# A 32-slot form for the first unit of an expert, and the first pair's token copies moved beside the gather

## Chip, cores and metric

One core of a Trainium2 chip runs the whole kernel. The metric is the device time of one execution in microseconds (us).

## The reference, cut to what matters

A two-layer encoder trunk over 256 tokens of width 1024, all in float32: layer 0 with a gating MLP, a state-space part and a dense SwiGLU, layer 1 with latent attention and, last, a top-2-of-8 expert SwiGLU. The change is in that last part:

```
logits = h @ w_router                       # 256 x 8
top_val, top_idx = top_k(logits, 2); gates = softmax(top_val)
for every token and each of its two experts e:
    y += gate * ((silu(h @ w1[e]) * (h @ w3[e])) @ w2[e])      # w1, w3: 1024 x 3584, w2: 3584 x 1024
```

With the inputs of this case the reference's router gives experts 0 to 7 these numbers of tokens: 62, 66, 42, 43, 30, 45, 34, 190 (evaluated from the reference).

## The kernel before, in words

**Weights.** They are streamed through `ring`, seven slots of 128 x 4096 floats; an item fills a slot. SyncE issues all their transfers in one order (lines 402 to 419): first 55 items for the layers, then the experts' 168. An expert's inner width of 3584 is cut into 7 chunks of 512. A pair is one chunk of two neighbouring experts A and B and has six items: w1 and w3 of A in two halves of the contraction (slots 0 and 1), of B (2, 3), and w2 of A (4) and of B (5). The loop over pairs runs 28 times: for each of the 7 chunks the pairs of experts (0, 1), (2, 3), (4, 5), (6, 7). Slot 6 is free by then and holds the tokens of the current pair (`hg_now`). An item's transfer waits on `slot_used` of its slot. PE raises that at the first matmul of the item after: `up(side, s, h, freed)` and `down_half(..., freed)` name the slot that is freed, 5 at A's first half, 0 at its second, then 1, 2, 3, 4.

**Tokens.** Each expert's tokens are gathered into units of 64 slots (`SUB`), at least one per expert: `subs` is 1 plus one for each of 64, 128, 192 that its count exceeds. VectorE works out counts, units and places (lines 1199 to 1209), the one-hot matrices `pick` in two halves (units 0 to 7, then 8 to 14; lines 1210 to 1221), and the plan: for each of the 28 pairs one number with both experts' units and the running count of units done, and one with their first units (lines 1223 to 1235, `plan_ready`). PE gathers the tokens by matmul with `pick` (line 1785), 8 groups for each half, one bank each; ScalarE copies each to `hg` (line 778, `hg_act` counts to 16). Then PE multiplies `ones` with the diagonal matrices of slots and gates (line 1791, banks 0 and 1), which puts each token's slots and gates into `rows` (ScalarE, line 782), for the matrices `spread` that bring the results back.

**The loop of a pair** (lines 1798 to 1886 on PE). POOL copies each unit from `hg` to `hg_now` (line 483); for the first pair after `plan_ready` and all 16 copies (lines 499 to 503), then it clears `ye` (line 505). PE starts the loop after all copies of `hg`, both of `rows` and the plan (lines 1794 to 1797). It reads the pair's number into registers; every unit s from 0 to 3 has code of its own, entered by a branch on the number of units (`later_subs`). "Up": for a half h, 16 matmuls of a unit (4 of the contraction, w1 or w3, two column strips j of 64), each 256 columns; a float32 matmul is two matmul records and two weight loads. The two strips stand side by side in the array and take 64 slots each. ScalarE applies silu (line 790), VectorE multiplies (line 1257), PE turns the result (line 1844), ScalarE copies it (line 794). "Down": 8 matmuls of 512 columns, again two strips (line 1851), and VectorE adds to `ye` (line 1263). The order on PE: A first half, A second half, B first half of its first unit, A's turns, B's other units, B second half, down A with B's first turns in its middle, down B. Behind each of the first two pairs VectorE also builds seven `spread` matrices (lines 1284 to 1288).

## Time and profile before

| | us |
|---|---|
| median of 3 runs (1505.22 to 1505.94) | 1505.55 |
| the profiled execution | 1508.62 |
| its span, first to last instruction | 1506.9 |
| PE busy in it | 1401.5 (93%) |
| the 16 DMA engines' queue of weights, share of the span | 75.2% |
| mean granted TensorE clock | 0.974 |

The page of the profile gives busy time and instructions of each engine, then the span in 40 slices of 37.7 us: tenths of busy time, the granted clock, and the transfer rate. PE is TensorE's matmul, PEld its weight load, DVE VectorE, ACT ScalarE, POOL GpSimd, SP SyncE; L1813 is line 1813 of the kernel. The chain of waits follows the execution back from its last instruction, each time to what released it.

### The profile page before, as it was taken

What the parts mean: (1) busy time and instruction counts of PE and PEld (TensorE: products, weight loads), DVE (VectorE), ACT (ScalarE), POOL (GpSimd) and SP (SyncE); (2) the same over time, 40 slices, a digit from 0 to 9 for tenths busy, and PEclk for the clock granted to TensorE, in tenths of its full rate; (3) what the DMA queues carried; (4) which work ended last, traced back from release to release, by engine and by line L of the source; (5) the groups of instructions that cost most, each with busy time, mean ns of one, the idle gap of its engine ahead of it and who ended that gap; (6) DMA issues with size and microseconds to landing.
All of it is one profiled execution on the core that took longest, in us unless ns stands there. A gap on an engine that the chain in (4) does not pass through costs nothing.

```text
span 1506.9 us, 29174 instructions
## 1 busy us (share of the span) xinstructions
PE 1401.5 (93%) x11756; PEld 944.6 (63%) x11757; DVE 414.0 (27%) x784; ACT 303.5 (20%) x522; POOL 87.7 (6%) x117
## 2 busy tenths in 40 slices
PE   5989989999999987979999999999999999899996
PEld 4776779999986776535545554554555554555455
DVE  4986246555324323240110101101011011010102
ACT  5452144333121214100110111101010011011101
POOL 0141000000000002000000000000000000000000
PEclk9999999999999988989999999999999999999998
DMA  9445883443566034999899999999999999999940
GB/s 399 182 169 229 371 324 124 193 159 113 190 273 267 1 158 179 346 402 421 329 390 429 402 392 429 414 377 428 430 374 411 428 405 392 428 398 390 428 177 29
DMA packets 33118, 466.40 MB, mean 310 GB/s; under 512 B 3680, under 2 KB 3808, under 8 KB 4256
## 3 DMA queue, kind: packets, MB, share of 16 engines
q1 hardware_dynamic: 32832, 464.56, 75.2%
q8 instruction: 49, 0.80, 0.2%
q0 software_dynamic: 224, 0.93, 0.2%
q14 instruction: 13, 0.11, 0.0%
HBM read 464.43 MB, written 1.05 MB: 309 GB/s over the span
## 4 chain that ended last, share of the span: by engine, by line
PE 81%; DMA 9%; DVE 5%; ACT 2%; issue 2%; DVEq 0%; POOLq 0%; SPq 0%; POOL 0%; PEldq 0%; ACTq 0%
PE psum L1813 31%; PE psum L1851 15%; PE psum L1553 8%; DMA ring<-in_moe 8%; PE psum L1570 4%; PE psum L1521 3%; PE psum L1322 2%; PE psum L1844 2%; PE psum L1629 2%; PE psum L1603 1%; PE psum L1433 1%; PE psum L1894 1%; PE psum L1785 1%; PE psum L1446 1%; PE psum L1716 1%
## 5 line engine op out<-in xcount | busy, mean ns | idle before, releaser
L1813 PE MATMUL psum<-ring 128*64 128x256 f32 x4928 | 551.7, 383 | 24.6 <-DMA ring<-in_moe 21.3
L1813 PEld LDWEIGHTS psum<-ring 128*64 128x64 f32 x4928 | 355.5, 138 | 221.4 <-issue 26.2
L1257 DVE TENSOR_TENSOR arena<-arena,psum 128x256 f32<-128x256 f32 x77 | 32.5, 422 | 546.4 <-ACT arena L790 543.8
L790 ACT ACTIVATE arena<-psum 128x256 f32<-128x256 f32 x77 | 29.5, 384 | 575.3 <-PE psum L1813 575.3
L1263 DVE TENSOR_TENSOR arena<-arena,psum 128x512 f32 x77 | 53.0, 688 | 233.0 <-PE psum L1851 233.0
L1851 PE MATMUL psum<-ring,arena 128*64 128x512 f32 x448 | 107.1, 599 | 0.0
L1553 PE MATMUL psum<-sq_r,arena_r 128*128 128x256 f32 x352 | 100.2, 285 | 7.0 <-DVE h_r L1075 5.5
L1851 PE MATMUL psum<-ring,spread 128*64 128x512 f32 x448 | 101.4, 594 | 0.1
L1553 PE MATMUL psum<-h_r,arena_r 128*128 128x256 f32 x352 | 99.8, 283 | 0.0
L1553 PE MATMUL psum<-sq_r,ring_r 128*128 128x256 f32 x352 | 99.4, 282 | 0.0
L483 POOL COPY ring<-arena 128x512 f32 x77 | 46.2, 616 | 795.4 <-PE psum L1813 770.2
L1060 DVE TENSOR_TENSOR ring_r<-ring,arena_r 128x1024 fp32r<-128x1024 f32 x66 | 77.1, 1222 | 55.6 <-ACT arena_r L693 55.5
L693 ACT ACTIVATE arena_r<-ring 128x1024 fp32r<-128x1024 f32 x66 | 65.2, 1050 | 60.4 <-PE psum L1570 47.0
L1553 PEld LDWEIGHTS psum<-sq_r,arena_r 128*128 128x128 f32 x352 | 67.0, 190 | 8.1 <-issue 8.1
L1851 PEld LDWEIGHTS psum<-ring,spread 128*64 128x64 f32 x448 | 31.4, 137 | 61.8 <-issue 58.6
L1553 PEld LDWEIGHTS psum<-sq_r,ring_r 128*128 128x128 f32 x352 | 67.2, 191 | 0.0
L1553 PEld LDWEIGHTS psum<-h_r,arena_r 128*128 128x128 f32 x352 | 67.1, 191 | 0.0
L1570 PE MATMUL psum<-arena_r 128*128 128x256 f32 x352 | 63.8, 282 | 2.8 <-PE psum L1553 2.8
L1322 PE MATMUL psum<-ring,cs_rows 128*32 128x128 f32 x1536 | 52.5, 296 | 7.3 <-DMA ring<-in_pre 4.0
L1570 PEld LDWEIGHTS psum<-arena_r 128*128 128x128 f32 x352 | 54.1, 189 | 3.8 <-issue 3.8
L1851 PEld LDWEIGHTS psum<-ring,arena 128*64 128x64 f32 x448 | 29.7, 136 | 40.7 <-issue 36.7
L1322 PEld LDWEIGHTS psum<-ring,cs_rows 128*32 128x32 f32 x1536 | 45.9, 120 | 13.1 <-issue 8.1
(303 smaller groups left out, 1334.6 us busy)
## 6 DMA issues: line engine op xcount, KB each, us to landing
ring<-in_moe SPq DMA_DIRECT2D x168, 2048.0 KB, 12.9
ring<-in_pre SPq DMA_DIRECT2D x48, 2048.0 KB, 12.0
ring<-in_pre SPq DMA_DIRECT2D x5, 1024.0 KB, 5.3
ring<-in_pre SPq DMA_DIRECT2D x1, 1536.0 KB, 12.2
arena<-in_pa SPq DMA_DIRECT2D x1, 1154.0 KB, 5.5
x<-in_x SPq DMA_DIRECT2D x1, 1024.0 KB, 7.5
out<-h SPq DMA_DIRECT2D x1, 1024.0 KB, 3.9
ring<-in_pre SPq DMA_DIRECT2D x1, 768.0 KB, 9.4
```

Source lines behind the costliest of these rows:

```text
L483: eng.tensor_copy(hg_now[:, side, s], hg[:, bass.ds(unit_at(start, s), 1)].rearrange("p a b c -> p (a b) c"))\
L693: eng.activation(hi_piece(f, n), w, ACT.Copy).then_inc(whi_ready, 1)
L1060: eng.tensor_tensor(ffn_piece(f, n, ring_r)[1], w, hi_piece(f, n).bitcast(F32), ALU.subtract).then_inc(wlo_ready, 1)
L1257: eng.tensor_tensor(act_e[:, s, :], act_e[:, s, :], bank[UP_BANK[side][s]][:, 256:512], ALU.mult)\
L1263: eng.tensor_tensor(own_y, own_y, bank[DOWN_BANK[side][s]], ALU.add).then_inc(e_added, 1)
L1322: ins = eng.matmul(ada_bank(a)[32 * j:32 * j + 32, 0:P], cs_rows[:, k, :], w[:, k, j * P:(j + 1) * P], start=k == 0, stop=k == KD - 1, til ...
L1521: ins = eng.matmul(bank[banks[m // 2]][:, (m % 2) * T:(m % 2) * T + T], w[:, k, m * P:(m + 1) * P], src[:, k, :], start=k == 0, stop=k == ...
L1553: ins = eng.matmul(bank[f % 4][:, o:o + T], w[:, k, :], v[:, k, :], start=k == 0 and j == 0, stop=k == KD - 1 and j == 2)
L1570: ins = eng.matmul(bank[4 + m // 2][:, (m % 2) * T:(m % 2) * T + T], w[:, m * P:(m + 1) * P], v[:, f % 4, :], start=f == 0 and m % 2 == 0 ...
L1629: ins = eng.matmul(bank[job % 4][:, i * T:(i + 1) * T], w[:, k, col + i * P:col + (i + 1) * P], z[:, src0 + k, :], start=k == 0, stop=k == ...
L1813: ins = eng.matmul(out[64 * j:64 * j + 64, 256 * which:256 * which + 256], hg_now[:, side, s, 4 * h + k, :], w[:, k, which, 256 * j:256 * ...
L1851: ins = eng.matmul(bank[DOWN_BANK[side][s]][64 * j:64 * j + 64, :], act_t[side][s][:, (t % 2) * P + (t // 2) * 64:(t % 2) * P + (t // 2) * ...
```

## The change

It gives the first unit of an expert a form of 32 slots. An expert has it (`small`) where its count exceeds as many of 32, 96, 160, 224 as of 64, 128, 192, 256, that is where all but the first 32 of its tokens fill their units of 64, or where it has at most 32. Tokens from the 33rd on then move 32 slots up. In the small form `up_small` puts four column strips of 32 side by side, one for each quarter of the chunk's 512 (128 columns of w1 and 128 of w3 each), so a half has again 16 matmuls of 256 columns; `down_small` has 8 matmuls of 512 columns in four strips, two of which hold partial sums of the same slots, which the matrices `spread` add up (`unit_of` gets 32 less in the upper halves). Weights are laid out anew for both forms, in the same number of bytes. PE chooses with If/Else around the first unit, at seven places of a pair.

Apart from that, POOL copies the first pair's units after the first 8 copies of `hg` instead of all 16, and clears `ye` after all 16; the matmul of line 1791 writes banks 4 and 5 after 14 copies instead of banks 0 and 1 after 10; and PE begins the loop without waiting for `rows` and for the last copies of `hg`.

```diff
@@ -82,7 +82,8 @@
-N_D = _cols(COLS_D, [("router", 64), ("slot", UNITS * SUB), ("tri", P), ("unit", UNITS), ("chunk", F_CHUNKS)])
+N_D = _cols(COLS_D, [("router", 64), ("slot", UNITS * SUB), ("tri", P), ("unit", UNITS), ("chunk", F_CHUNKS), ("edge", 8), ("index", UNITS),
+                      ("half", 1)])
...
@@ -337,10 +344,14 @@
+        def code_of(eng, b):
+
+            return eng.value_load(plan_int[0:1, 0, bass.ds(b, 1)], min_val=1, max_val=256 * UNITS * F_CHUNKS)
+
         def pair_of(eng, b):
 
-            code = eng.value_load(plan_int[0:1, 0, bass.ds(b, 1)], min_val=1, max_val=64 * UNITS * F_CHUNKS)
-            n_a, n_b, base = code & 7, (code >> 3) & 7, code >> 6
+            code = code_of(eng, b)
+            n_a, n_b, base = code & 7, (code >> 4) & 7, code >> 8
             return n_a, n_b, base, base + n_a
...
@@ -367,6 +378,13 @@
+        def by_tile(v):
+            return v.rearrange("p (q n) -> p q n", q=2)
+
+        def up_part(side, s, which):
+
+            return bank[UP_BANK[side][s]].rearrange("p (q c n) -> p q c n", q=2, c=2)[:, :, which, :]
...
@@ -497,11 +514,13 @@
                 eng.wait_ge(plan_ready, 1)
+                eng.wait_ge(hg_act, KD)
+                of = pair_of(eng, 0)
+                start_a, start_b = starts_of(eng, 0)
+                all_subs(eng, of[0], lambda s: fetch(0, s, start_a))
+                all_subs(eng, of[1], lambda s: fetch(1, s, start_b))
+                eng.wait_ge(rows_mm, 1)
                 eng.wait_ge(hg_act, 2 * KD)
-                fetch_a(0, None)
-                of = pair_of(eng, 0)
-                fetch_b(0, of)
-                eng.wait_ge(rows_mm, 1)
                 eng.memset(ye[:, 0:13, :], 0.0).then_inc(ye_zero, 1)
                 fetch_a(1, of[3])
                 with eng.Fori(1, PAIRS - 1) as b:
@@ -779,7 +798,7 @@
                 eng.wait_ge(rows_mm, 1)
                 for i in range(2):
-                    eng.activation(rows[:, 2 * i:2 * i + 2, :], bank[i].rearrange("p (a b) -> p a b", a=2), ACT.Copy)\
+                    eng.activation(rows[:, 2 * i:2 * i + 2, :], bank[4 + i].rearrange("p (a b) -> p a b", a=2), ACT.Copy)\
...
@@ -787,7 +806,7 @@
-                        eng.activation(act_e[:, s, :], bank[UP_BANK[side][s]][:, 0:256], ACT.Silu).then_inc(e_silu, 1)
+                        eng.activation(by_tile(act_e[:, s, :]), up_part(side, s, 0), ACT.Silu).then_inc(e_silu, 1)
...
@@ -1191,19 +1210,23 @@
-                eng.memset(subs, 1.0)
                 eng.memset(ends[:, 0:1], 0.0)
-                eng.tensor_copy(unit_of, unit_no)
 
                 eng.wait_ge(pos_mm, 1)
                 link(eng.tensor_copy(cnt, bank[5][:, 16:24]))
-                for sub in range(1, SUBS):
-                    link(eng.tensor_scalar(over, cnt, float(SUB * sub), None, ALU.is_gt))
-                    link(eng.tensor_tensor(subs, subs, over, ALU.add))
+                b_edge = [P, E_N, 8]
+                link(eng.tensor_tensor(over.rearrange("p a b c -> p a (b c)"), cnt.unsqueeze(2).to_broadcast(b_edge),
+                                       edge.unsqueeze(1).to_broadcast(b_edge), ALU.is_gt))
+                link(eng.tensor_reduce(counted, over, AX.X, ALU.add))
+                link(eng.tensor_scalar(subs, counted[:, :, 0], 1.0, None, ALU.add))
+                link(eng.tensor_tensor(small, subs, counted[:, :, 1], ALU.subtract))
                 link(eng.tensor_tensor_scan(ends[:, 1:E_N + 1], kp("step"), subs, 0.0, ALU.mult, ALU.add))
                 starts = ends[:, 0:E_N]
                 link(eng.scalar_tensor_tensor(place, starts.unsqueeze(1).to_broadcast(b3), float(SUB),
                                               bank[5][:, 0:16].rearrange("p (a b) -> p a b", a=TT), ALU.mult, ALU.add))
+                link(eng.scalar_tensor_tensor(moved, bank[5][:, 0:16].rearrange("p (a b) -> p a b", a=TT), float(SUB // 2),
+                                              small.unsqueeze(1).to_broadcast(b3), ALU.is_ge, ALU.mult))
+                link(eng.scalar_tensor_tensor(place, moved, float(SUB // 2), place, ALU.mult, ALU.add))
...
@@ -1220,12 +1243,13 @@
-                two = subs.rearrange("p (a b) -> p b a", b=2)
+                link(eng.scalar_tensor_tensor(coded, small, 8.0, subs, ALU.mult, ALU.add))
+                two = coded.rearrange("p (a b) -> p b a", b=2)
...
-                link(eng.scalar_tensor_tensor(quad[:, 0, :], two[:, 1, :], 8.0, two[:, 0, :], ALU.mult, ALU.add))
-                link(eng.scalar_tensor_tensor(quad[:, 0, :], at[:, 0, :], 64.0, quad[:, 0, :], ALU.mult, ALU.add))
+                link(eng.scalar_tensor_tensor(quad[:, 0, :], two[:, 1, :], 16.0, two[:, 0, :], ALU.mult, ALU.add))
+                link(eng.scalar_tensor_tensor(quad[:, 0, :], at[:, 0, :], 256.0, quad[:, 0, :], ALU.mult, ALU.add))
...
@@ -1233,6 +1257,13 @@
+                b_head = [P, UNITS, E_N]
+                link(eng.tensor_tensor(headed, index.unsqueeze(2).to_broadcast(b_head), starts.unsqueeze(1).to_broadcast(b_head),
+                                       ALU.is_equal))
+                link(eng.tensor_tensor(headed, headed, small.unsqueeze(1).to_broadcast(b_head), ALU.mult))
+                link(eng.tensor_reduce(is_head, headed, AX.X, ALU.add))
+                link(eng.scalar_tensor_tensor(unit_of, is_head, half_no, unit_no, ALU.mult, ALU.add))
...
@@ -1786,45 +1817,69 @@
...
                 eng.wait_ge(rows_ready, 1)
-                eng.wait_ge(hg_act, KD + 2)
+                eng.wait_ge(hg_act, KD + 6)
                 for i in range(2):
-                    ins = eng.matmul(bank[i], ones[:, :], diag[:, 2 * i:2 * i + 2].rearrange("p a b c -> p (a b c)"),
+                    ins = eng.matmul(bank[4 + i], ones[:, :], diag[:, 2 * i:2 * i + 2].rearrange("p a b c -> p (a b c)"),
                                      start=True, stop=True)
                 ins.then_inc(rows_mm, 1)
-                eng.wait_ge(hg_act, 2 * KD)
-                eng.wait_ge(rows_act, 2)
                 eng.wait_ge(plan_ready, 1)
                 eng.sem_inc(e_up, 1)
                 with eng.Fori(0, PAIRS) as b:
-                    n_a, n_b, base_a, base_b = pair_of(eng, b)
+                    code = code_of(eng, b)
+                    n_a, small_a, n_b, small_b, base_a = code & 7, code & 8, (code >> 4) & 7, code & 128, code >> 8
+                    base_b = base_a + n_a
+
                     def landed(m):
                         eng.wait_ge(item_in[m], b * 16 + 16 * (USES[m] + 1))
 
                     def up(side, s, h, freed):
 
                         m = 2 * side + h
-                        if s == 0:
-                            landed(m)
-                        w = ring[:, m, :].rearrange("p (k c n) -> p k c n", k=4, c=2)
+                        w = ring[:, m, :].rearrange("p (k q n) -> p k q n", k=4, q=4)
                         out = bank[UP_BANK[side][s]]
                         for k in range(4):
-                            for which in range(2):
+                            for q in range(2):
                                 for j in range(2):
-                                    ins = eng.matmul(out[64 * j:64 * j + 64, 256 * which:256 * which + 256],
-                                                     hg_now[:, side, s, 4 * h + k, :], w[:, k, which, 256 * j:256 * j + 256],
-                                                     start=h == 0 and k == 0 and which == 0, stop=h == 1 and k == 3,
+                                    ins = eng.matmul(out[64 * j:64 * j + 64, 256 * q:256 * q + 256],
+                                                     hg_now[:, side, s, 4 * h + k, :], w[:, k, 2 * j + q, :],
+                                                     start=h == 0 and k == 0 and q == 0, stop=h == 1 and k == 3,
                                                      tile_position=(0, 64 * j), skip_group_check=True)
-                                    if s == 0 and k == 0 and which == 0 and j == 0:
+                                    if s == 0 and k == 0 and q == 0 and j == 0:
                                         ins.then_inc(slot_used[freed], 1)
                         if h == 1:
                             ins.then_inc(e_up, 1)
+
+                    def up_small(side, h, freed):
+
+                        m = 2 * side + h
+                        w = ring[:, m, :].rearrange("p (k q n) -> p k q n", k=4, q=4)
+                        for k in range(4):
+                            for q in range(4):
+                                ins = eng.matmul(bank[UP_BANK[side][0]][32 * q:32 * q + 32, 0:256],
+                                                 hg_now[:, side, 0, 4 * h + k, 0:32], w[:, k, q, :],
+                                                 start=h == 0 and k == 0, stop=h == 1 and k == 3,
+                                                 tile_position=(0, 32 * q), skip_group_check=True)
+                                if k == 0 and q == 0:
+                                    ins.then_inc(slot_used[freed], 1)
+                        if h == 1:
+                            ins.then_inc(e_up, 1)
+
+                    def head_up(side, h, freed, small):
+                        landed(2 * side + h)
+                        with eng.If(small > 0):
+                            up_small(side, h, freed)
+                        with eng.Else():
+                            up(side, 0, h, freed)
 
                     def up_a(s, h):
                         if h == 0:
                             eng.wait_ge(hg_ready, base_a + (s + 1))
                             if s == 0:
                                 eng.wait_ge(e_act, base_a + 1)
-                        up(0, s, h, 0 if h else 5)
+                        if s == 0:
+                            head_up(0, h, 0 if h else 5, small_a)
+                        else:
+                            up(0, s, h, None)
 
                     def up_b(s, h):
                         if h == 0:
@@ -1833,7 +1888,10 @@
                                 eng.wait_ge(e_act, base_a + ((n_a & 4) + 1))
                             else:
                                 eng.wait_ge(e_act, base_b + 1)
-                        up(1, s, h, 2 if h else 1)
+                        if s == 0:
+                            head_up(1, h, 2 if h else 1, small_b)
+                        else:
+                            up(1, s, h, None)
                         if s == 0 and h == 0:
                             eng.wait_ge(e_added, base_a + 1)
                             all_subs(eng, n_a, lambda r: turn(0, base_a, r))
@@ -1856,26 +1914,50 @@
...
+                    def down_small(side, ts, freed=()):
+
+                        w = ring[:, 4 + side, :].rearrange("p (k n) -> p k n", k=4)
+                        for t in ts:
+                            for j in range(2):
+                                at = 64 * j + 32 * (t // 2)
+                                ins = eng.matmul(bank[DOWN_BANK[side][0]][at:at + 32, :], act_t[side][0][:, 32 * t:32 * t + 32],
+                                                 w[:, t, 512 * j:512 * j + 512], start=t % 2 == 0, stop=t % 2 == 1,
+                                                 tile_position=(0, at))
+                                if t == 0 and j < len(freed):
+                                    ins.then_inc(slot_used[freed[j]], 1)
+                        return ins
+
                     def down_a(s):
                         eng.wait_ge(e_copied, base_a + (s + 1))
-                        if s == 0:
-                            eng.wait_ge(e_added, base_a + 1)
-                            landed(4)
-                        elif s >= 2:
-                            eng.wait_ge(e_added, base_a + s)
-                        down_half(0, s, (0, 1), () if s else (3,))
-                        if s == 0:
-                            turn(1, base_b, 0)
-                            later_subs(eng, n_b, lambda r: turn(1, base_b, r), 1, 2)
-                        down_half(0, s, (2, 3)).then_inc(e_down, 1)
+                        if s:
+                            if s >= 2:
+                                eng.wait_ge(e_added, base_a + s)
+                            down_half(0, s, (0, 1, 2, 3)).then_inc(e_down, 1)
+                            return
+                        eng.wait_ge(e_added, base_a + 1)
+                        landed(4)
+                        with eng.If(small_a > 0):
+                            down_small(0, (0, 2), (3,))
+                        with eng.Else():
+                            down_half(0, 0, (0, 1), (3,))
+                        turn(1, base_b, 0)
+                        later_subs(eng, n_b, lambda r: turn(1, base_b, r), 1, 2)
+                        with eng.If(small_a > 0):
+                            down_small(0, (1, 3)).then_inc(e_down, 1)
+                        with eng.Else():
+                            down_half(0, 0, (2, 3)).then_inc(e_down, 1)
 
                     def down_b(s):
                         eng.wait_ge(e_copied, base_b + (s + 1))
-                        if s == 0:
-                            landed(5)
-                        else:
+                        if s:
                             eng.wait_ge(e_added, base_b + s)
-                        down_half(1, s, (0, 1, 2, 3), () if s else (4,)).then_inc(e_down, 1)
+                            down_half(1, s, (0, 1, 2, 3)).then_inc(e_down, 1)
+                            return
+                        landed(5)
+                        with eng.If(small_b > 0):
+                            down_small(1, (0, 2, 1, 3), (4,)).then_inc(e_down, 1)
+                        with eng.Else():
+                            down_half(1, 0, (0, 1, 2, 3), (4,)).then_inc(e_down, 1)
 
...
-    put(pd, COLS_D, "chunk", np.arange(F_CHUNKS, dtype=f)[None, :] * 64)
+    put(pd, COLS_D, "chunk", np.arange(F_CHUNKS, dtype=f)[None, :] * 256)
+    put(pd, COLS_D, "edge", np.array([64, 128, 192, 256, 32, 96, 160, 224], f)[None, :])
+    put(pd, COLS_D, "index", np.arange(UNITS, dtype=f)[None, :])
+    put(pd, COLS_D, "half", np.where(np.arange(P) % SUB >= SUB // 2, -float(SUB // 2), 0.0)[:, None])
...
@@ -2034,7 +2119,8 @@
-                moe[c, e // 2, 2 * (e % 2) + hf] = both[4 * hf:4 * hf + 4].transpose(2, 0, 1, 3).reshape(P, -1)
+                moe[c, e // 2, 2 * (e % 2) + hf] = both[4 * hf:4 * hf + 4].reshape(4, 2, P, 4, P)\
+                    .transpose(2, 0, 3, 1, 4).reshape(P, -1)
```

## Rows read from the trace of the kernel before

**Rows 1.** The page, its parts 1 to 3.

```profile
PE 1401.5 (93%) x11756; PEld 944.6 (63%) x11757; DVE 414.0 (27%) x784; ACT 303.5 (20%) x522; POOL 87.7 (6%) x117
...
GB/s 399 182 169 229 371 324 124 193 159 113 190 273 267 1 158 179 346 402 421 329 390 429 402 392 429 414 377 428 430 374 411 428 405 392 428 398 390 428 177 29
...
q8 instruction: 49, 0.80, 0.2%
```

**Rows 2.** The chain in order of time, 732 to 1471 us: start, us, what.

```profile
732.24 10.36 PE psum L1813 x96
...
855.21 10.36 PE psum L1813 x96
...
887.49 10.36 PE psum L1813 x96
...
920.81 20.77 DMA ring<-in_moe
...
978.17 10.36 PE psum L1813 x96
...
1460.79 10.47 PE psum L1851 x48
```

**Rows 3.** Timeline at the start of the loop, PE, ACT and POOL: start, us, engine.

```profile
592.79 1.88 PE L1791 MATMUL psum<-sq,ones 128*128 128x512 f32 x4
597.38 12.27 PE L1813 MATMUL psum<-ring 128*64 128x256 f32 x96 [2.71 <-issue]
...
594.71 1.08 ACT L782 ACTIVATE arena<-psum 128x512 f32<-128x512 f32 x2 [1.17 <-PE psum L1791]
...
595.24 0.61 POOL L483 COPY ring<-arena 128x512 f32 x1 [23.80 <-issue]
```

**Rows 4.** Timeline of PE in P3: in brackets the idle time before.

```profile
936.72 3.67 PE L1813 MATMUL psum<-ring 128*64 128x256 f32 x32 [1.22 <-DMA ring<-in_moe]
```

**Rows 5.** Windows, a stretch of 4 us: last columns clock, DMA share, GB/s.

```profile
855.00:859.00 4.00, 4.00 (x40) 2.66 (x38) 0.69 (x1) 0.00 (x0) 0.00 (x0) 1.00 0.63 180
```

**Rows 6.** Line 419, one issue each at 732.8, 888.1 and 1348.9: issue to landing.

```profile
DMA to landing us min/median/max: 7.8/7.8/7.8
...
DMA to landing us min/median/max: 9.4/9.4/9.4
...
DMA to landing us min/median/max: 7.5/7.5/7.5
```

**Rows 7.** Groups of instructions, line 1322: busy us, mean ns.

```profile
L1322 PE MATMUL psum<-ring,cs_rows 128*32 128x128 f32 x1536 | 52.5, 296 | 7.3 <-DMA ring<-in_pre 4.0 <-DVE mod L851 2.1 <-PE psum L1716 0.5
```

**Rows 8.** Timeline of PE in the second pair.

```profile
645.79 0.69 PE L1844 MATMUL psum<-keep,arena 128*128 128x128 f32 x2 [3.87 <-DVE arena L1257]
646.62 6.46 PE L1813 MATMUL psum<-ring 128*64 128x256 f32 x32
```

**Rows 9.** Timeline of DVE in the plan, and of PE at the gather.

```profile
572.54 0.17 DVE L1201 TENSOR_SCALAR arena<-arena 128x8 f32<-128x8 f32 x1
...
577.49 15.46 PE L1785 MATMUL psum<-arena_r 128*128 128x512 f32 x64 [4.92 <-DVE arena_r L1216]
```

**Rows 10.** DMA queues up to 597.3 and from there to 632; windows to 597.3.

```profile
q8 instruction: 41, 0.67, 0.5%
...
q8 instruction: 6, 0.10, 1.1%
...
0.00:597.30 597.30, 535.36 (x5250) 468.10 (x5251) 297.76 (x565) 207.02 (x335) 36.59 (x41) 0.95 0.53 210
```

**Rows 11.** Line 415, three issues at 549.6 to 550.5; DMA queues, 557 to 568.

```profile
DMA to landing us min/median/max: 7.5/12.1/17.7
...
q8 instruction: 1, 0.02, 0.6%
```

**Rows 12.** Windows in the second pair and in a P3.

```profile
640.00:650.00 10.00, 5.99 (x36) 3.30 (x34) 3.31 (x8) 0.38 (x1) 0.00 (x0) 0.77 0.96 401
931.00:946.00 15.00, 11.64 (x102) 7.50 (x104) 1.11 (x2) 0.59 (x2) 0.61 (x1) 1.00 1.01 428
```

17 lines of the change are left out of this document (11 added, 6 removed).

## The prediction

> **What bounds the kernel now.** I read the page first [rows 1]: PE is busy for 93% of the span, and from the middle on the transfers run near 430 GB/s in some slices and near 375 to 400 in others. So two things are near their limit in the expert loop, and the question is which wait ends last. The chain in order of time [rows 2] gives the beat. The loop runs seven chunks of four pairs, P0 to P3. P0 begins at 732.24, 855.21 and 978.17: 122.96 us per chunk. The sixth of these chunks ends with the loop at 1471.26, so six take 739.0; the first took 134.9 (597.38 [rows 3] to 732.24). In each steady chunk the chain leaves PE once, for a transfer that lands at 941.58. The PE timeline [rows 4] shows it: in P3 PE waits 1.2 us for an item. One item is 2048 KB, at 430 GB/s 4.88 us; I use 4.89 as the spacing of items. The windows of 4 us [rows 5] show the other half: while PE goes from P3 to P0 the transfers fall to 180 GB/s, as no slot is free. PE and DMA starve each other in turn.
>
> I call the six items of a pair A0, A1, B0, B1 (up weights, in halves), AD, BD (down). Each item's first matmul frees the item before it. The 122.96 can be rebuilt: P0 takes 32.28 (855.21 to 887.49); P1's first matmul frees the slot of P1's own BD, 0.6 later it is issued, and lands 9.4 later [rows 6]; nine transfers more (44.0) bring P3's B0; from its landing to the next P0 PE has 36.6 of work without a wait (941.58 to 978.17). Sum 122.9.
>
> **The small units.** The router's counts make 11 units per chunk. The first unit is small where the count's last, partly filled 64 holds at most 32: expert 1 (66) in P0 and expert 4 (30) in P2, two of 11. A half unit of "up" is 32 matmul records in 3.45 us (96 in 10.36 [rows 2]), a "down" 3.49 (48 in 10.47). The small form keeps the number of instructions and puts four 32-wide strips abreast where two of 64 stood, so it should take half: 1.73 per half unit. The kernel has four strips abreast in L1322: 1536 records of 128 columns in 52.5 us [rows 7], 34 ns each, so 68 ns for 256 columns and 2.2 us for 32. That is the upper bound, and 1.73 the lower; I take 1.73, as the two strips of the group itself run abreast without loss and L1322 has shorter matmuls to hide its weight loads. A small unit saves 4.1 to 5.2 us, I take 5.2: P0 becomes 27.1, P2 16.5 of work.
>
> **Steady chunks.** The route above becomes 117.8 (P0 shorter by 5.2). All 24 transfers back to back give 117.4. A third route now is longest: P0's first matmul frees its own BD (0.6), this lands 7.5 to 9.9 later (six times, first 7.8, last 7.5, mean 8.3 [rows 6]), 15 transfers (73.4) bring P3's B0, and 36.6 remain, as P3 has no small unit: 118.9, between 118.1 and 120.5. With P0 at 27.1, P1's B1 is freed 18.5 into the chunk and due at 29.6, its AD at 22.9 and due at 34.5: over 10 us ahead, so the dips of [rows 5] after P0 should go. Six chunks: 739.0 less 713.4 = 25.6 saved, of 62 us that PE no longer has to work: P2's 5.2 only makes PE wait for items earlier, from P2's B0 on.
>
> **First chunk.** There PE waits at the turns of P1 and P2 for VectorE (3.87 us at 645.79 [rows 8]), which builds seven gate matrices behind each of the first two pairs. P0 saves 5.2. In P2 the turn still waits for VectorE, so what "up" saves is waited away, and only "down" saves 1.7. Together 6.9.
>
> **Start of the loop.** Before, the matmuls of L1791 end at 594.67, ScalarE copies their result until 595.79, and PE's first loop matmul is at 597.38 [rows 3], 1.6 later: loop set-up and the load of the pair's code, done behind the wait. POOL copies the first unit at 595.24, because it waits for all 16 copies of ScalarE. After the change POOL's three copies sit beside the second half of the gather, and PE's set-up runs while L1791 is in the array. L1791 itself writes banks 4 and 5 and waits for six copies of the second half, which are out before PE's gather ends. So PE starts between 594.7 and 596.3; I take 595.3, a gain of 2.1 (1.1 to 2.7). POOL's memset of ye, moved behind one more wait, is over 20 us early for its reader.
>
> **VectorE's plan.** Between the counts and the place of each token, six dependent operations of 0.17 us are replaced by six, one of them on 64 elements; PE waits for this chain [rows 9]. Cost 0 to 0.5, I take 0.1. One more ahead of the plan and four behind it delay the gate rows by about 1 us, beside the gather, behind which alone PE reads them. The two-piece reads of silu and product, the wider table and the changed weight order leave counts and bytes nearly as they are and lie beside matmuls; in P2 the turn of B now has 0.9 us of "down" as cover where 1.7 stood, and if that is short it falls where PE waits for items anyway.
>
> **PE's program.** This is the cost that speaks against the change. Every unit's code is written out, and seven If/Else per pair add small forms: 4 halves of 64 instructions and 4 "down" groups, 64 in all, together 320 on top of 1312. The DMA view shows what PE's program costs [rows 10]: 41 instruction packets of 16 KB by 597.3 us for 10,501 matmuls and loads, so 256 instructions each, and six more until 632. The page counts 49 in all [rows 1], so two are left for all the rest. The loop (about 5.4 packets with its branches) is thus held after its first pass. The new one is 6.7 packets. It starts at about 41.6 (10,501 and some 160 branches and waits, by 256), so it touches eight packets where the old one touched seven, and no row shows whether eight and one fetched ahead stay. What a fetch costs others: of three items issued together the last landed 17.7 after its issue while one packet was fetched [rows 11], so the three came 11.0 from first to last where 9.8 is two spacings: 1.2 for one fetch. The lower bound is nothing, if it falls in slack. My sum takes the loop as held: cost 0. The Trainium skill, "Runtime: NRT & Kernel Launch", section "Instruction fetch mechanics", says PE's instruction memory is 128 KiB, 2048 instructions refilled in 16 KiB blocks, and that a taken branch to code outside the window waits for a fetch. By the page, the old loop with one block ahead fills those eight blocks exactly, and the new loop needs a ninth.
>
> **Sum.** 25.6 + 6.9 + 2.1 - 0.1 = 34.5; I give back 2 for waits in P2 that may lower the clock for a moment: 32.5. Against the profiled execution (span 1506.9, its time 1508.62) that is 1476.1; it ran 3.07 above the median of 1505.55, so the forecast is **1473**. With the bounds (118.1 to 120.5 per chunk, first chunk and start 4.5 to 9.6, clock) 1465 to 1484.
>
> **Rivals.**
> 1. *The loop is fetched again, all of it* (slower). Eight packets per pair put 20 on the 15 transfers of the longest route. At 0.6 each, the middle of the bounds, that is 12 per chunk, 84 over seven, so 1557; at 1.2 it is 1640. It is slower than before from 0.24 us a fetch. For it: the new loop touches more blocks than any row shows to be held, and code that runs in a circle one block too large may lose each block before its turn. Against: in the trace nothing of a loop was ever fetched twice. Chance 0.20.
> 2. *Two blocks change places* at each jump back. Five fetches on the route, 3 per chunk, 21 in all: 1494. Chance 0.16.
> 3. *The clock falls in P2.* PE will wait up to 2.8 us between items there. After a wait of 3.87 the granted clock of 640 to 650 is 0.77, a mean over full and half speed (2.4 and 1.2 GHz), and a half unit takes 6.46, 3.0 too long [rows 8, 12]; through waits of 1.2 in P3 it stays 1.00. Three microseconds on six chunks: 1491. Chance 0.08.
> 4. *Nothing gained:* the chip's counts make no small unit, or the strips don't run abreast. Then 1504. Chance 0.05. Should only one of the two be small, P0's unit alone gives nearly all.
>
> **The numbers.** The forecast has 0.46; 0.05 is left for what I don't see. A measurement of this kernel tells 0.2%, 3 us, from no change. Faster by more: forecast, rivals 2 and 3, and a little: 0.72. Same: 0.06. Slower: 0.22. The range 1464 to 1509 takes in the forecast, rivals 2 to 4.
>
> **What would show it.** Right: P0 starts 118 to 121 apart; transfers at 420 to 430 GB/s through P0 and P1 and one dip at most; waits on ring items from P2's B0 to P3's B0; P0 in 27.1; first loop matmul near 595.3; seven instruction packets in the first pass and none later. Wrong: instruction packets in every pair, P0 starts over 123 apart, a granted clock under 1 in P2, small groups over 2.2 us, or dips in GB/s that stay.

## The result and the profile after

The changed kernel takes **1883.67 us** (median of 4 runs, 1880.4 to 1894.5), the kernel before 1505.38 beside it (4 runs, 1504.02 to 1505.94): a ratio of 1.2527, interval 1.2473 to 1.2581. It is 378 us slower where 32 us faster were forecast. The profiled execution has a span of 1879.0.

The page of the changed kernel, lines of its parts 1 to 5:

```profile
PE 1449.8 (77%) x11756; PEld 944.4 (50%) x11757; DVE 414.3 (22%) x787; ACT 303.6 (16%) x522; POOL 88.3 (5%) x117
...
PEclk9999999999988878987988798789888987888789
...
GB/s 364 147 192 384 255 135 214 123 237 274 75 129 231 272 289 298 321 300 280 251 272 295 279 258 285 302 312 239 301 299 295 251 283 280 291 251 292 300 131 24
...
q8 instruction: 286, 4.69, 1.0%
...
PE 74%; issue 20%; DVE 3%; ACT 2%; DMA 0%; SPq 0%; POOL 0%; DVEq 0%; PEldq 0%; ACTq 0%; POOLq 0%
...
L1843 PE MATMUL psum<-ring 128*64 128x256 f32 x4032 | 537.0, 431 | 267.4 <-issue 261.5
...
L1858 PE MATMUL psum<-ring 128*32 128x256 f32 x896 | 83.8, 501 | 78.6 <-issue 76.6
```

Against [rows 1]: the matmul count is the same, 11756, yet the share of PE falls from 93 to 77%. It is not the transfers that took its place: they fall from around 400 GB/s in the loop to some 230 to 320, and in the chain of waits DMA stands at 0%. What took it is "issue", time in which PE waits for nothing that the trace shows, at 20% of the chain. The one count that changed with it is the instruction queue: 286 packets of 16 KB where [rows 1] has 49. The last two lines say where PE stands: at the "up" matmuls, plain (261.5) and small (76.6).

One steady pair without a small unit, P1 from 802.4 to 844.2, by the DMA view and the timeline of PE:

```profile
GB/s 110 63 0 16 0 204 188 392 455 408 361 235 267 392 423 455 376 251 376 376 455 345 110 0 16 0 219 188 392 439 408 408 220 408 392 439 439 361 345 439
...
q8 instruction: 9, 0.15, 1.5%
```

```profile
805.86 10.04 PE L1843 MATMUL psum<-ring 128*64 128x256 f32 x64 [7.12 <-issue]
816.63 3.67 PE L1843 MATMUL psum<-ring 128*64 128x256 f32 x32 [0.73 <-issue]
820.23 0.44 PE L1902 MATMUL psum<-keep,arena 128*128 128x128 f32 x2
827.63 5.95 PE L1843 MATMUL psum<-ring 128*64 128x256 f32 x32 [6.96 <-issue]
```

Nine packets arrive in one pair, though every pair runs through the same loop. PE stands 7.12 us behind the jump back and 6.96 before the second half; towards the end of each stand the transfers stop (GB/s 0 to 16), since no slot comes free while PE stands. The pair takes 41.8 us. Over the loop it is nine packets a pair from the second pair on (237 more in all than before), but for one, the first P0 after the first chunk, with two packets and 33.1 us. The clock adds its share: after standing, the 32 half-unit matmuls at 827.63 take 5.95 where 3.67 is the time at 816.63.

How much is standing and how much is clock, by a window over the loop of the changed kernel, and the same of the version held in the end (experiment e10, below):

```profile
850.00:1800.00 950.00, 671.11 (x4675) 345.08 (x4676) 63.25 (x114) 69.66 (x135) 35.37 (x59) 0.84 0.74 281
```

```profile
725.20:1390.80 665.60, 647.38 (x5090) 341.55 (x5088) 68.82 (x125) 75.71 (x147) 37.84 (x63) 1.00 1.00 422
```

Columns: window and its length; busy us of PE, its weight load, VectorE, ScalarE, POOL; clock, DMA share, GB/s. 5090 matmul records take 647.4 us at clock 1.00, so 4675 would take 594.6; they take 671.1, 76.5 more, at 0.84. The rest of the 950, 278.9, is idle, 262 us more than the 17 that the other has for so many records. e10 has one small unit per chunk where the changed kernel has two, so here is also the window of e5 (below), the changed kernel itself with its loop held:

```profile
850.00:1320.00 470.00, 440.79 (x3584) 232.84 (x3582) 47.42 (x87) 51.74 (x102) 26.30 (x44) 0.99 1.00 423
```

By this one 4675 records would take 575 us with 38 us idle, so the matmuls take 96 longer and the idle time is 241 more. By either window about three quarters of the loss is PE standing and one quarter the lower clock.

The other steps of the change do show. The start, by the timeline:

```profile
591.79 1.88 PE L1822 MATMUL psum<-sq,ones 128*128 128x512 f32 x4
593.60 7.13 PE L1843 MATMUL psum<-ring 128*64 128x256 f32 x64
600.65 1.93 PE L1858 MATMUL psum<-ring 128*32 128x256 f32 x32
602.52 0.44 PE L1902 MATMUL psum<-keep,arena 128*128 128x128 f32 x2
```

The loop's first matmul follows the last of the gather with no gap, 1.81 after its start where [rows 3] has 4.59: 2.8 gained. And the small half unit takes 1.87 from start to next instruction where a plain one takes 3.45 to 3.60: the four strips run abreast.

### The profile page after: what moved, and what is told of

The parts are those of the page before. It is cut to its first block, busy times and chain, and to the rows that moved or that the text cites. A ratio compares the mean times of both kernels' runs of the same rounds, so it can differ in the third digit from the quotient of the medians.

```text
span 1879.0 us, 29471 instructions
## 1 busy us (share of the span) xinstructions
PE 1449.8 (77%) x11756; PEld 944.4 (50%) x11757; DVE 414.3 (22%) x787; ACT 303.6 (16%) x522; POOL 88.3 (5%) x117
## 4 chain that ended last, share of the span: by engine, by line
PE 74%; issue 20%; DVE 3%; ACT 2%; DMA 0%; SPq 0%; POOL 0%; DVEq 0%; PEldq 0%; ACTq 0%; POOLq 0%
PE psum L1843 29%; PE psum L1909 12%; PE psum L1584 7%; PE psum L1858 4%; PE psum L1601 3%; PE psum L1552 2%; PE psum L1353 2%; PE psum L1923 1%; PE psum L1902 1%; PE psum L1660 1%; PE psum L1634 1%; PE psum L1464 1%; PE psum L1976 1%; PE psum L1816 1%; PE psum L1477 1%
## 5 line engine op out<-in xcount | busy, mean ns | idle before, releaser
L1843 PE MATMUL psum<-ring 128*64 128x256 f32 x4032 | 537.0, 431 | 267.4 <-issue 261.5
L1843 PEld LDWEIGHTS psum<-ring 128*64 128x64 f32 x4032 | 336.7, 157 | 472.7 <-issue 376.1
L1858 PE MATMUL psum<-ring 128*32 128x256 f32 x896 | 83.8, 501 | 78.6 <-issue 76.6
L1858 PEld LDWEIGHTS psum<-ring 128*32 128x32 f32 x896 | 35.0, 136 | 126.8 <-issue 119.5
L1909 PE MATMUL psum<-ring,spread 128*64 128x512 f32 x336 | 76.6, 598 | 6.7 <-issue 6.7
L1909 PE MATMUL psum<-ring,arena 128*64 128x512 f32 x336 | 80.4, 598 | 0.0
L1909 PE MATMUL psum<-ring,cs_rows 128*64 128x512 f32 x224 | 50.8, 595 | 0.0
```

What stands on the lines that cost most here:

```text
L1843: ins = eng.matmul(out[64 * j:64 * j + 64, 256 * q:256 * q + 256], hg_now[:, side, s, 4 * h + k, :], w[:, k, 2 * j + q, :], start=h == 0 a ...
L1858: ins = eng.matmul(bank[UP_BANK[side][0]][32 * q:32 * q + 32, 0:256], hg_now[:, side, 0, 4 * h + k, 0:32], w[:, k, q, :], start=h == 0 and ...
L1909: ins = eng.matmul(bank[DOWN_BANK[side][s]][64 * j:64 * j + 64, :], act_t[side][s][:, (t % 2) * P + (t // 2) * 64:(t % 2) * P + (t // 2) * ...
```

## Experiments

My theory after the result: PE's memory for instructions holds eight blocks of 256 instructions. A loop that touches seven stays, with one fetched ahead; one that touches eight loses each block before its turn. Rivals: the small form itself (its branches, its strips) makes PE stand, or the new start does. The place of the loop is counted in the compiled program, in blocks of 256 from PE's first instruction: before it runs from 41.62 to 47.02 (1381 instructions), after from 41.62 to 48.33 (1717).

| | loop in blocks | q8 packets | us (runs) | ratio to before, interval |
|---|---|---|---|---|
| changed kernel | 41.62 to 48.33 | 286 | 1883.67 (4) | 1.2527, 1.2473 to 1.2581 |
| e1: + 129 early | 42.13 to 48.83 | 294 | 1995.74 (4) | 1.3243, 1.321 to 1.3277 |
| e2: + 215 early | 42.46 to 49.17 | 294 | 1931.17 (2) | 1.2811, 1.2775 to 1.2847 |
| e3: before + 336 never run | 41.63 to 48.34 | 293 | 2016.12 (2) | 1.3375, 1.3327 to 1.3423 |
| e4: before + start alone | as before | 49 | 1502.64 (10) | 0.9972, 0.996 to 0.9984 |
| e5: + 65 early | 41.88 to 48.58 | 50 | 1485.52 (4) | 0.9852, 0.9814 to 0.989 |
| e8: e3 + 65 early | 41.88 to 48.59 | 50 | 1513.5 (7) | 1.0042, 1.0025 to 1.0059 |
| e6: B small, + 65 early | 41.88 to 47.92 | 50 | 1484.53 (4) | 0.9844, 0.981 to 0.9878 |
| e7: A small, + 65 early | 41.88 to 47.93 | 50 | 1508.12 (10) | 1.0009, 0.9989 to 1.0029 |
| e9: + 65 late | 41.87 to 48.58 | 50 | 1483.47 (4) | 0.9859, 0.9839 to 0.9879 |
| **e10: B small, no padding** | 41.62 to 47.67 | 49 | **1477.52** (5) | 0.9818, 0.9798 to 0.9837 |
| e12: B small, + 65 late | 41.87 to 47.93 | 50 | 1484.08 (4) | 0.986, 0.9841 to 0.9879 |
| e11: before + 65 early | 41.88 to 47.27 | 49 | 1512.43 (6) | 1.0056, 1.0035 to 1.0077 |

Beside e1 to e4 the kernel before took 1506.74 (13 runs), beside e5 to e8 1506.89 (18), beside e9 to e12 1504.82 (11).

**e1, e2: the place of the loop moved by padding.** Semaphore increments at PE's start, 129 and 215 of them, move all that follows by half a block and by 0.84:

```
         @block.tensor
         def _(eng):
+            for _pad in range(129):
+                eng.sem_inc(spare, 1)
```

> The changed kernel with 129 semaphore increments ahead of PE's first matmul, where PE waits for the first items anyway; nothing else differs. They shift the loop, 1717 instructions or 6.71 packets long, so that by the count of the program it lies in packets 42.1 to 48.8 and touches seven, as the loop before does, not eight. Theory F (the loop's code no longer stays held and every pair fetches it again, 237 packets in the changed kernel, and PE stands at each): no instruction packets in the steady loop and the time forecast for a held loop, 1465 to 1495 us. Rival S (the small forms and their branches are themselves slow): 1884 as the changed kernel. Rival D (the fetched packets hold up the weights' transfers): as F.

> The same with 215 increments: the loop lies in packets 42.5 to 49.2 and touches eight again. Theory F: slow again, 1800 to 1950 us, some 8 instruction packets per pair. Rival S: 1884. If it is as fast as the run with 129, the number of packets touched isn't what decides, and the padding itself did something.

Both stay slow, with nine packets in each steady pair; e2 lies in the range expected for it. The increments do not all fit into PE's first wait, as the expectation for e1 has it. PE's first matmul in e1 and in e2, by the timeline (it is at 10.21 in the changed kernel):

```profile
20.70 5.93 PE L1345 MATMUL psum<-sq,ones 128*128 128x256 f32 x16 [20.70 <-issue]
34.03 6.33 PE L1345 MATMUL psum<-sq,ones 128*128 128x256 f32 x16 [34.03 <-issue]
```

So PE begins 10 and 24 us later, and 86 increments more take 13.3 us, 0.155 each. Of the 112 us that e1 takes over the changed kernel this is a tenth; the rest stays open, as its packets are nearly as many (294 for 286). The expectation for e1 missed: by the compiled program's own count its loop touches seven blocks, 42 to 48. Either the theory was wrong or the count was off by instructions that run ahead of the kernel's own program, which the compiled file doesn't show. e5 tests that.

**e3: long code in the kernel before.** 336 instructions that never run, at the end of the loop, behind a test that is never true:

```
                     all_subs(eng, n_b, down_b)
+                    with eng.If(n_a > 6):
+                        for _dead in range(336):
+                            eng.sem_inc(spare, 1)
```

> The kernel before with 336 semaphore increments at the end of the pair's loop in a branch that is never taken (a pair would need seven units): the loop is as long as the changed kernel's and touches eight packets, with no small form and no other part of the change. Theory F: as slow as the change made it, or nearly, 1800 to 1900 us. Rival S: 1505 plus 28 jumps, under 1515.

This has neither small form nor new start, and is the slowest of all. Its page:

```profile
q8 instruction: 293, 4.80, 1.0%
...
PE 71%; issue 22%; DVE 2%; ACT 1%; POOLq 0%; POOL 0%; DVEq 0%; ACTq 0%
```

So 336 instructions that nobody executes cost 509 us; 2016 lies above the 1800 to 1900 expected. Neither rival is needed: the length of the loop in memory is enough. The small form and the new start cost nothing of the kind themselves, as e5 shows below. With 293 - 49 = 244 packets more it is 2.1 us for each.

**e4: the start alone,** on the kernel before: POOL's copies of the first pair, banks 4 and 5 for the row matmuls, and PE without its two waits. Two cuts of the edit:

```
                 eng.wait_ge(plan_ready, 1)
+                eng.wait_ge(hg_act, KD)
+                of = pair_of(eng, 0)
+                start_a, start_b = starts_of(eng, 0)
+                all_subs(eng, of[0], lambda s: fetch(0, s, start_a))
+                all_subs(eng, of[1], lambda s: fetch(1, s, start_b))
+                eng.wait_ge(rows_mm, 1)
                 eng.wait_ge(hg_act, 2 * KD)
-                fetch_a(0, None)
-                of = pair_of(eng, 0)
-                fetch_b(0, of)
-                eng.wait_ge(rows_mm, 1)
...
-                eng.wait_ge(hg_act, KD + 2)
+                eng.wait_ge(hg_act, KD + 6)
                 for i in range(2):
-                    ins = eng.matmul(bank[i], ones[:, :], diag[:, 2 * i:2 * i + 2].rearrange("p a b c -> p (a b c)"),
+                    ins = eng.matmul(bank[4 + i], ones[:, :], diag[:, 2 * i:2 * i + 2].rearrange("p a b c -> p (a b c)"),
                                      start=True, stop=True)
                 ins.then_inc(rows_mm, 1)
-                eng.wait_ge(hg_act, 2 * KD)
-                eng.wait_ge(rows_act, 2)
                 eng.wait_ge(plan_ready, 1)
```

> The kernel before with only the start of the loop from the change (POOL's first copies after 8 copies of ScalarE, the matmul of gate rows in banks 4 and 5, PE without the two waits). First loop matmul at about 595.3 where it was 597.38; 2.1 us faster (1.1 to 2.7), 1503.3, by every theory; PE's loop stays in seven packets.

```profile
592.89 1.88 PE L1792 MATMUL psum<-sq,ones 128*128 128x512 f32 x4
594.70 5.62 PE L1812 MATMUL psum<-ring 128*64 128x256 f32 x50
```

PE's timeline: no gap, 1.81 from start to start where [rows 3] has 4.59. That is 2.8; the ratio gives 4.2 (2.4 to 6.0), which holds the 2.8 and lies a little above the 2.1 forecast.

**e5, e8: the loop moved to seven blocks.** 65 increments at PE's start, otherwise e5 is the changed kernel and e8 is e3.

> The changed kernel with 65 increments ahead of PE's first matmul. The run with 129 had nine instruction packets in every pair, so its loop cannot have touched seven: what is loaded ahead of the kernel's own first instruction must shift it, by 43 to 97 instructions if eight held packets is the limit and one is fetched ahead (43 at least, or the run with 129 would have touched seven; 97 at most, or the kernel before would touch eight). Theory F then says that with 65 the loop (1717 instructions) touches seven: no instruction packets in the steady loop and 1465 to 1495 us. Theory L (it is the length that decides, between 1380 and 1717 instructions, wherever the loop lies): nine packets per pair again, 1880 to 2000 us.

> The kernel before with the 336 instructions that never run, and 65 increments ahead. Theory F: touches seven, held, 1505 to 1515 us where it was 2016 without the 65. Theory L: still about 2000.

A stretch of e5, 762.2 to 783.0, most of it P1, by the DMA view; there is no row for the instruction queue, and none in the window from 666 to 1445 either:

```profile
GB/s 441 441 441 441 347 378 410 473 473 441 441 410 378 410 473 473 441 410 410 315 504 441 473 473 378 410 347 473 473 441 473 410 347 410 473 473 441 441 410 315
...
q1 hardware_dynamic: 605, 8.86, 100.3%
```

65 instructions that do nothing take 398 us off the changed kernel and 503 off e3; no code was shortened. The same 1717 instructions of loop are held at one place and fetched in every pair at another. It also fits e1. The loop runs behind a shift s, from what lies ahead of the compiled program, which no run shows by itself. If seven blocks are held and eight are not, three rows bound it: e5 (41.88 to 48.58) is held, so it touches 42 to 48, and s is under 0.42; e1 (42.13 to 48.83) is not, so s is over 0.17; and e10 below (41.62 to 47.67) is held, so s is under 0.33. With s between 0.17 and 0.33, 43 to 84 instructions, all thirteen rows of the table obey this one rule (at most seven touched is held, eight is not), and so does the kernel before (seven blocks); the ten other rows had no part in fitting s. That the memory has eight blocks, one of them for the block ahead, is the theory behind the rule and not shown itself. The Trainium skill, "Runtime: NRT & Kernel Launch", section "Instruction fetch mechanics", gives PE 2048 instructions in blocks of 256, which is eight; seven and one fetched ahead agree with that. By the same section of the Trainium skill the blocks come in order, at a cost that is mostly hidden, and a taken branch out of the window waits for a fetch: the trace agrees with both, with 41 packets by 597.3 us, of which PE is busy 535.4 [rows 10], and with the 7.12 us of standing behind the jump back.

**e6, e7: which small unit counts.** e6 leaves out A's small form and its branches, e7 B's; both with the 65 early increments. The cut of e6 (e7 is its mirror):

```
                 link(eng.tensor_tensor(small, subs, counted[:, :, 1], ALU.subtract))
+                link(eng.memset(small.rearrange("p (a b) -> p b a", b=2)[:, 0, :], 0.0))
...
-                        with eng.If(small_a > 0):
-                            down_small(0, (1, 3)).then_inc(e_down, 1)
-                        with eng.Else():
-                            down_half(0, 0, (2, 3)).then_inc(e_down, 1)
+                        down_half(0, 0, (2, 3)).then_inc(e_down, 1)
```

> The changed kernel with the small form for the second expert of a pair alone (the code for the first is left out, and its experts have units of 64 only), and 65 increments: the loop is 1548 instructions long, so only expert 1's unit in P0 is small. It touches seven packets or fewer. Theory F: held; the steady chunk keeps its length of 118.9 since P2's small unit only makes PE wait, so within 3 us of the run with both, 1468 to 1498. Theory L: held or not, as its limit lies above or below 1548. If the routes of the forecast are wrong and PE's work counts, it is 36 us (7 times 5.2) behind the one with both.

> The same for the first expert of a pair alone: only expert 4's unit in P2 is small. Theory F with the routes of the forecast: held, but P0 is 32.3 long again, so the steady chunk stays near 123 and only the start (2 us) and the first chunk's P2 (1.7) are gained: 1498 to 1506. If PE's work counts: 36 us under the kernel before, 1470.

B's small unit, in P0, carries the gain: 1484.53 with it alone, 1485.52 with both. A's, in P2, gives nothing in the steady chunks, as forecast. e7 took 1508.12, over the 1498 to 1506 expected: its first loop matmul is at 606.95 where before has 597.38, as late as in the other runs with 65 early increments (below). The chain of e7 in order of time, P0 to P0, has 122.77 us (740.17 to 862.94) as before, and longer waits for transfers in between:

```profile
740.17 10.36 PE psum L1847 x96
...
787.80 14.09 DMA ring<-in_moe
802.87 23.48 DMA ring<-in_moe
...
862.94 10.36 PE psum L1847 x96
```

**e9 to e12: the last ten microseconds.** e5 was held, yet 12 us over the forecast. Its trace starts the loop late. The timeline of PE at the gather and the start of the loop, of e5:

```profile
587.10 15.41 PE L1819 MATMUL psum<-arena_r 128*128 128x512 f32 x64 [5.02 <-DVE arena_r L1240]
602.35 1.88 PE L1825 MATMUL psum<-sq,ones 128*128 128x512 f32 x4
604.16 7.13 PE L1846 MATMUL psum<-ring 128*64 128x256 f32 x64
```

e9 and e12 put the increments where PE waits for the plan, e10 needs none, e11 puts them into the kernel before:

```
                 ada_turn(22)
                 ada_turn(23)
+                for _pad in range(65):
+                    eng.sem_inc(spare, 1)
```

> The changed kernel with the same 65 semaphore increments on PE, now after the turn of job 23, where PE waits some 5 us for the DVE's plan, instead of at its start. The loop lies at 41.87 to 48.58 packets as in the padding of 65 at the start (1485.5 us), so no packet is fetched in the steady pairs. Theory (that kernel's first loop matmul at 604.16 instead of 593.60 came from the padding's move of all packet borders between 0 and 130 us, where the clock fell to 0.61): the first loop matmul is back at about 594, and the time is 1485.5 - 9.6 = about 1476, ratio 0.980. Rival 1, the 10 us come from code that is fetched ahead of the loop whatever the place: 1485. Rival 2, the loop is fetched again for a cause other than its place: 1884.

> The small form for expert B alone (chunk step P0 of the steady chunk), with no padding anywhere: the loop is 1548 instructions, 41.62 to 47.67 packets, so it touches seven packets, with the preamble's shift of 0.2 to 0.3 too. Theory (a loop that touches seven is held; B's small unit carries the whole gain): no packet in the steady pairs, 1484.5 - 9.6 = about 1475, ratio 0.979. Rival, seven is too many where the loop starts in the first third of a packet less than at 41.87, or the end spills over with the shift (47.67 + 0.33 or more): 9 packets of 16 KB per pair and over 1850.

> The small form for B alone with the 65 increments late, after the turn of job 23: loop at 41.87 to 47.93 packets. Theory: held as in the one with the padding at the start (1484.5) and without its loss ahead of the loop: about 1475, the same as without padding. Rival: as with the padding at the start, 1484.

> The kernel before with the 65 increments at PE's start: loop at 41.87 to 47.27 packets, held either way. Theory (the moved packet borders cost 7 to 10 us ahead of the loop): first loop matmul near 607 instead of 597.4, time 1513 to 1517, ratio 1.005 to 1.008. Rival, the loss ahead of the loop belongs to the changed kernel's own early part: 1505 to 1508, ratio 1.000.

PE's timeline at the gather, of e12 and then of e10:

```profile
582.21 15.37 PE L1820 MATMUL psum<-arena_r 128*128 128x512 f32 x64 [9.03 <-issue]
```

```profile
578.97 15.52 PE L1817 MATMUL psum<-arena_r 128*128 128x512 f32 x64 [5.15 <-DVE arena_r L1240]
```

These rows of the timeline are e12's and e10's, the same kernel with and without late padding. The increments do not fit into the wait: they fill 9.03 us, 0.14 each, where the wait was 5.15, so PE starts the gather 3.9 later, and the ratio of e12 is 0.0042 worse, 6 us. The 1476 expected for e9 and the 1475 for e12 were missed so, by 1483.47 and 1484.08. Early increments cost as much in another way. The windows from 100 to 120 of e5 and of before:

```profile
100.00:120.00 20.00, 15.01 (x219) 12.39 (x220) 15.71 (x37) 3.67 (x5) 7.17 (x6) 0.63 0.50 204
```

```profile
100.00:120.00 20.00, 17.59 (x247) 12.48 (x246) 19.55 (x36) 5.59 (x7) 7.10 (x5) 0.91 0.54 211
```

The granted clock is 0.63 where it was 0.91; it is 0.63 to 0.65 in the profiled executions of e5 to e8, whose loops all start at 604 to 607. PE's waits for "issue" between 90 and 135 are 1.4 us in e5 and e8, 0.4 in before: with all borders between packets moved, PE stands longer in that stretch. e11's median is 7.6 us above the kernel before, within the forecast 7 to 10; but its profiled execution is the fastest of six, with waits of 2.2 us in that stretch, the clock at 0.83 and the loop 2.4 us late, not 10. That the moved borders lower the clock is thus argued from those traces, not isolated, and why it does so in some executions more than in others stays open.

e10 beats both kernels: **1477.52**, ratio 0.9818 (0.9798 to 0.9837), near the 1475 expected, with the start, B's small form and a loop of 1548 instructions at 41.62 to 47.67, which is held where it lies. Leaving out the half that gained nothing made the other half fit.

## Why the prediction was wrong, step by step

The step that failed is in "PE's program": **"My sum takes the loop as held: cost 0."** The count under it was right (256 instructions a packet, 6.7 packets, a start near 41.6, eight blocks touched for seven), and so was the warning that no row shows eight to stay. But the sum took the hopeful side of it.

**Rival 1** was the right mechanism with the wrong price. It forecast eight packets per pair (nine came) and charged each 0.6 to 1.2 us of transfer time on the path, 1557 to 1640. The transfers were not the path any more: PE itself stood. The fetches cost 1.7 us each in the changed kernel against e10 ((1883.7 - 1477.5) / 237), standing and lower clock together, so 406 us in all, and 2.1 each in e3. The bound was drawn from a packet fetched ahead beside running code [rows 11]; no row of before shows a fetch inside the loop for which PE stands, and so the upper end of the range, 1509, did not reach it. **Rival 2** (two blocks change places) did not happen: nine come in every pair but one. **Rival 3** (the clock falls in P2) is seen in e5, where P2 has its small unit. PE's timeline and the window there:

```profile
804.59 5.35 PE L1912 MATMUL psum<-ring,spread 128*64 128x512 f32 x16 [2.49 <-DMA ring<-in_moe]
```

```profile
804.00:810.00 6.00, 5.41 (x20) 1.73 (x22) 0.00 (x0) 0.00 (x0) 0.00 (x0) 0.72 1.01 431
```

Behind a wait of 2.49 the clock is 0.72 and the matmuls take 5.35 for 3.65. But PE waits for items in P3 again, and the first P0 starts of e5 are 118.8, 118.7 and 119.1 apart: it cost nothing. **Rival 4** did not happen: the small groups are there and take half the time.

The other steps can be read in e10, where the loop is held. Its chain in order of time, the starts of P0:

```profile
728.88 6.91 PE psum L1844 x64
...
790.02 20.63 DMA ring<-in_moe
...
847.60 6.91 PE psum L1844 x64
...
966.29 6.91 PE psum L1844 x64
...
1084.86 6.91 PE psum L1844 x64
...
1203.90 6.91 PE psum L1844 x64
```

**Steady chunks**: P0 starts 118.7, 118.7, 118.6 and 119.0 apart; the step said 118.9. The route is the one named: P0's BD is issued 0.6 behind P0's first matmul, lands 7.6 later by the row below, that of its issue line at 848.2 (8.3 forecast as a mean), 15 transfers later (73.6) P3's B0 is in, and 36.9 of work without a wait remain. The rate is 422 GB/s in the loop (window above) where before has 405 in the same stretch (725.2 to 1390.8).

```profile
DMA to landing us min/median/max: 7.6/7.6/7.6
```

Where PE waits now, by the timeline of e10 in P3:

```profile
800.89 3.67 PE L1844 MATMUL psum<-ring 128*64 128x256 f32 x32 [0.74 <-DMA ring<-in_moe]
805.78 3.67 PE L1844 MATMUL psum<-ring 128*64 128x256 f32 x32 [1.22 <-DMA ring<-in_moe]
811.15 3.67 PE L1844 MATMUL psum<-ring 128*64 128x256 f32 x32 [1.69 <-DMA ring<-in_moe]
```

e5, with P2's small unit as well, waits already from P2's B1 on (0.52 to 2.49 us; the step said B0), and so gives back what it saves there, as the step said.

**The small units**: 1.87 per half unit for 1.73, so P0 took 27.8 and not 27.1, a saving of 4.5 for 5.2. In the steady chunks this cost nothing, as P0's work is not on the route. (By its own bound of 2.2 per half unit the least saving of a unit is 3.8, not 4.1.)

**First chunk**: mis-sized. From the loop's first matmul to the second chunk's P0 e10 takes 132.75 (596.13 to 728.88) where before has 134.9 and the forecast said 128.0: 2.1 gained for 6.9. P0 gains 3.9 for 5.2 (34.0 before, 30.1 in e10), and P2 loses 1.7, where its small unit, which e10 does not have, was to gain 1.7. Two things ate it: the cold loop's code now comes too late for PE in P0, which in before it did not, and the clock falls harder behind the turn of P2. PE's timeline of e10 in the first chunk, then the windows behind P2's turn, of e10 and of before:

```profile
614.05 1.67 PE L1844 MATMUL psum<-ring 128*64 128x256 f32 x13 [0.78 <-issue]
620.87 1.92 PE L1925 MATMUL psum<-ring,spread 128*32 128x512 f32 x16 [0.76 <-issue]
...
670.63 0.44 PE L1904 MATMUL psum<-keep,arena 128*128 128x128 f32 x2 [4.90 <-DVE arena L1289]
671.72 6.64 PE L1844 MATMUL psum<-ring 128*64 128x256 f32 x32 [0.65 <-issue]
```

```profile
671.70:678.30 6.60, 6.58 (x34) 3.77 (x36) 0.00 (x0) 0.00 (x0) 0.00 (x0) 0.54 1.01 425
```

```profile
676.50:681.60 5.10, 5.04 (x34) 3.06 (x36) 0.00 (x0) 0.09 (x1) 0.00 (x0) 0.70 0.99 414
```

In e10 1.5 of P0's saving goes to waits for "issue" (0.78 and 0.76). The matmuls behind P2's turn take 6.64 at a clock of 0.54 where before has 5.16 at 0.70, so from the turn to P3 it is 14.9 us for 13.2. The wait ahead of them is as long in both, 4.90 and 4.91; why the clock falls further in e10 is open. In the version with both forms, e5, the turn's wait grew from 4.91 to 8.03, as the step said for "up", and P2 took 27.4 for 28.6, 1.2 gained for 1.7.

**Start of the loop**: 2.8 for 2.1; there is no gap at all. But e10 reaches the gather 1.5 later than before (578.97 for 577.49), of which the plan's wait below has 0.2; the rest is not explained. **VectorE's plan**: PE's wait ahead of the gather is 5.03 (after) to 5.15 (e10) for 4.92 [rows 9]: 0.1 to 0.2 for 0.1.

**The sum without the failed step**: from the terms as measured in e10, the loop starts 0.8 later than forecast, the first chunk takes 4.8 more, six chunks 0.9 less together (728.88 to 1441.35, 712.5 for 713.4), and the 2 given back for waits in P2 were not needed. 1476.1 + 0.8 + 4.8 - 0.9 - 2 = 1478.8; its profiled execution took 1478.76. So near a forecast of 1476.1 it came partly by luck: 5.6 too little and 2.9 too much stand in the sum.

## What to carry to other kernels

Before adding code to a loop, count its instructions from the first to the last, branches not taken included, and the block in which it begins: here the gain was 27 us and the cost of one block too many 406. If the count says that the loop touches more blocks than any trace shows to be held, take the loop as fetched, and price each fetch as time in which the engine stands. When a loop suddenly shows "issue" and instruction packets in every pass, first cut the special case that gains nothing, and try a few dozen instructions of padding as a test.

## What the runs showed of the hardware

- PE's loop of 1717 instructions is held or not by where it begins: 0 packets per pair against 9. A jump back over 6.7 blocks found its target without a fetch in e5, so the window for branches is here at least seven blocks, where the Trainium skill, "Runtime: NRT & Kernel Launch", section "Instruction fetch mechanics", speaks of two; the measurement decides.
- A loop one block too large costs 1.7 to 2.1 us for each packet, 15 to 19 us for each pair. It does not matter whether the code runs: 336 instructions that never run cost 509 us.
- In the changed kernel one pair of 28 (769.3 to 802.4) fetched 2 packets and not 9, and took 33.1 us. Why is open.
- A semaphore increment on PE took 0.14 us (65 in at most 9.03, e12) to 0.155 us (86 more in 13.3, e1 and e2).
- After PE has stood for 7 us, 32 half-unit matmuls took 5.95 for 3.67; from 850 to 1800 the clock was 0.84 for 1.00, a quarter of the loss.
